# Twelve gate products of the merge moved into the attention of the second block

## The chip, the cores and the metric

The kernel is one program on one core of a Trainium2 chip. The metric is the device time of one execution in microseconds; lower is better. A profile of one execution goes with it: every instruction of the engines TensorE (PE), VectorE (DVE), ScalarE (ACT) and GpSimd (POOL), and the transfers that SyncE (SP) issues.

## What is computed

Two transformer blocks of two layers each over 256 tokens of width 1024, batch 1, all in float32. The change lies in the second block, whose layer is, cut to what matters:

```python
def hybrid_layer(x, norm_g, w_in, w_br_a, w_br_b, w_br_c, w_out, cos, sin):
    h = rmsnorm(x, norm_g)
    proj = h @ w_in                                    # 1024 x 8388
    (a_q, a_k, a_v, a_g, b_q, b_k, b_v, b_g, i_q, i_k, i_w,
     c_q, c_k, c_v, c_g, m_g) = jnp.split(proj, IN_OFFSETS, axis=-1)
    ya = moba_attention(...) * jax.nn.silu(a_g)        # 6 heads
    yb = dsa_attention(...) * jax.nn.silu(b_g)         # 6 heads, keys picked by the top 64 scores
    yc = dilated_mixture(...) * jax.nn.silu(c_g)       # 3 groups of 4 heads, one softmax over all
    gates = jax.nn.sigmoid(m_g).reshape(bsz, seq, 3, 1024)
    merged = (gates[:, :, 0] * (ya @ w_br_a)
              + gates[:, :, 1] * (yb @ w_br_b)
              + gates[:, :, 2] * (yc @ w_br_c))
    return x + merged @ w_out
```

## The kernel before

Every large product is done in three parts: a float32 weight is split on the chip into a leading part `wh` (ScalarE, L1085) and a rest `wl` (VectorE, L1367), and `product` (L609) issues three matmuls per 128x128 tile, in a one-pass format (L611 to L613). Weights come in units of 1 MB: SP loads them into a ring of three (`raw`), as soon as the rest of the unit three places earlier is made; `wh` and `wl` are rings of two, so the split of a unit waits until the products of the unit two places earlier are done. Each engine's order is written out by hand, and an engine runs its instructions in that order: whatever waits holds up all that stands behind it.

A layer of the second block runs norm2, proj2, gates2 (four units of gate columns), att2, merge2, wout2.

**att2** has 16 steps, in pairs (tokens 0 to 127, then 128 to 255; below "narrow" and "wide", since the second sees 256 keys): three pairs of kind A, three of kind B (with the picked mask, which needs `picks_done`), two of kind M (the three dilated groups side by side: 384 and 768 columns a head). In turn i of its loop, PE does `logits(i)` (L812, and L817 for the mask), `turn_probs(i-2)` (transposes of the probabilities, L832) and `values(i-3)` (L845). Between them a step goes through DVE (`shifts`: row maximum L1576 and L1578), ACT (`probs`: exponentials, L1163), DVE (`shares`: reciprocal, L1592), POOL (the scaling, L1946), PE (transposes), ACT (`keep_turned`, L1178). After a pair's `values`, DVE multiplies with the silu gate (`gate`, L1609, which counts `gated`), ACT and DVE split the result for the next product (`lead` L1189, `keep_mixed` L1602, which counts `mix_split`). The output bank in PSUM is taken again by a later pair's first `values` only when `gated` has counted. In step i, DVE does `shifts(i)`, `shares(i-1)`, `gate(i-4)`, `keep_mixed(i-5)`. Kind M writes its exponentials over the scores of the step two earlier, so ACT does `keep_turned(i-2)` ahead of `probs(i)` there.

**merge2** has four parts of 256 columns. In each, PE does three gate products (`gate_groups`: a 1 MB unit, 48 matmuls each), ACT takes each through a sigmoid into `mgate`, and then PE does the three branch products from one more unit (18, 18 and 12 matmuls), which DVE multiplies with the gates, adds up and splits (L1808, L1814, L1817, L1818; `merged_ready`). Each `group_done` lets ACT and DVE split a further unit (`split_ahead`).

**wout2** multiplies the merged rows with the output weights in two halves; the first needs the first two merged parts, the second the other two.

Of the kernel before, what the change touches and what calls it, by code (L numbers as in the profile page):

```python
# [7 lines left out]
ALU = mybir.AluOpType  # L8
# [64 lines left out]
MERGE_GATE = 5316  # L73

# [23 lines left out]
def build_program(nc, a, consts, out):  # L98
    ctx = ExitStack()
    with ctx:  # L100
# [32 lines left out]
        rope1 = sb("rope1", [P, NT, 128])  # L133
        rope2 = sb("rope2", [P, NT, 128])
        wmask = sb("wmask", [P, NT, SEQ])
        dftL = sb("dftL", [P, NT, 512])
        dftC = sb("dftC", [P, 2, P])
# [47 lines left out]
        mgate = work[:, 0:3072].rearrange("p (s g n) -> p s g n", s=2, g=3)  # L185
# [6 lines left out]
        TURN, OUT1, OUT2, BESIDE = (4, 5), (6, 6), (6, 7), 7  # L192
# [19 lines left out]
        def splits_beside(step, l):  # L212

            if step == "att2":
                return {3: (2, 0)}
            done = ada_slots(l) // 2 + 1
            return {done: (1, 1), done + 2: (2, 0)}
# [74 lines left out]
        merged_ready = sem("merged_ready")  # L292
        final_ready = sem("final_ready")
# [56 lines left out]
        def pairs_second():  # L350

            found = []
            for kind in "AB":
                for j in range(3):
                    for t in X:
# [3 lines left out]
                        found.append(dict(  # L359
# [15 lines left out]
            return found  # L375

        att, att_at = {}, dict(step=0, turn=0, exp=0, pair=0, gate=0)
        for step, l in program:
# [3 lines left out]
            for i, u in enumerate(steps):  # L382
# [73 lines left out]
        for step, l in program:  # L456
# [20 lines left out]
            if step == "gates2":  # L477
                for pieces in GATE_UNITS:
# [4 lines left out]
                    plan(loads, group_done, plan_count.next(group_done))  # L483
            if step == "merge2":
                for p in range(4):
                    for br in range(3):
                        c0 = MERGE_GATE + D * br + 256 * p
                        plan([(raw3(len(units), 256), kview(a["w_in_2"][l], 0, 8, c0, c0 + 256))],
                             group_done, plan_count.next(group_done))
# [101 lines left out]
        def _(pe):  # L591
# [121 lines left out]
            def narrow(u, k0, k1, rhs, free):  # L713

                b = WIDE[pj[0] % 5]
                pj[0] += 1
                o = bank(b)
                hi, lo = parts(split_of[u], 256)
                for f in range(2):
# [4 lines left out]
                mm.then_inc(group_done, 1)  # L724
                freed[b] = (free, c.next(free))
# [76 lines left out]
            def attention(steps, out_banks, beside=None):  # L802
# [33 lines left out]
                def values(u):  # L836

                    pe.wait_ge(probT_ready, u["turn1"])
                    at = out_banks[u["pair"] % 2]
# [9 lines left out]
                    if u["n"] == 1:  # L849
                        freed[at] = (gated, u["gate1"]) if out_banks is OUT2 else (mix_split, u["pair"] + 1)  # L850

                for i in range(len(steps) + 3):
                    if i < len(steps):
                        if steps[i]["kind"] == "B" and steps[i - 1]["kind"] == "A":
                            pe.wait_ge(picks_done, c.next(picks_done, 2))
                        logits(steps[i])
                    if beside:
# [1189 lines left out]
```

## Time and profile before

| what | us |
|---|---|
| median of three runs | 1742.49 (1736.54 to 1750.02) |
| the profiled execution | 1737.68, with a span of 1735.9 |
| PE busy | 1579.1 (91% of the span) |
| DVE, ACT, POOL busy | 946.0, 650.2, 265.3 |
| share of PE in the chain of work that ended last | 77% |
| q1 (all weights) | 232.86 MB, 41.7% of 16 engines' span |

A row of the windows gives a stretch (from:to in us from the span's start), its length, the busy time of PE, of PE's weight load (PEld), of DVE, ACT and POOL, each with the number of instructions, the granted clock, and the share and rate of the DMA engines. A busy share is an average; the stages differ. A matmul's recorded time overlaps the next one's, so the distance between starts is what counts in a row of matmuls. The granted clock stands as a share of full speed (1.00 is 2.4 GHz, 0.50 is 1.2 GHz).

### The profile page before, as it was taken

The numbers are of one execution on the slowest core, as the hardware profiler recorded it, in microseconds if no ns is written. First come the engines' busy times: TensorE is split into PE (matmuls) and PEld (weight loads), VectorE is DVE, ScalarE is ACT, GpSimd is POOL, SyncE is SP. The second block draws the span as 40 slices with busy tenths as digits, with TensorE's granted clock in tenths as the row PEclk, the third lists the DMA queues.
The fourth block names the chain that finished last, engine by engine and source line by source line (L and its number), as shares of the span: only waits on it lengthen the run. The fifth ranks groups of instructions, "written<-read, shape, count | busy, mean of one in ns | idle before, by whom it ended". The sixth has DMA issues, their size and how long they took to land.

```text
span 1735.9 us, 23533 instructions
## 1 busy us (share of the span) xinstructions
PE 1579.1 (91%) x9394; PEld 1291.8 (74%) x9394; DVE 946.0 (54%) x1332; ACT 650.2 (37%) x947; POOL 265.3 (15%) x230
## 2 busy tenths in 40 slices
PE   4999969999999997999889996999789989997997
PEld 2774538888888886855679996789479968875996
DVE  2634533545445457634366766788425667863464
ACT  2433442421121124334343334444533444454333
POOL 0215430100000001215200001120520012125000
PEclk8999999999999999999999998999889989988999
DMA  8328722222222222358245554456105545540352
GB/s 335 114 80 308 235 57 73 70 98 91 92 92 92 96 97 74 121 188 245 77 140 177 192 184 150 145 160 188 42 15 181 182 127 177 163 146 1 115 177 98
DMA packets 168671, 234.19 MB, mean 135 GB/s; under 512 B 8928, under 2 KB 116480, under 8 KB 168448
## 3 DMA queue, kind: packets, MB, share of 16 engines
q1 hardware_dynamic: 168576, 232.86, 41.7%
q8 instruction: 67, 1.10, 0.2%
q14 instruction: 28, 0.23, 0.0%
HBM read 231.79 MB, written 1.05 MB: 134 GB/s over the span
## 4 chain that ended last, share of the span: by engine, by line
PE 77%; DVE 8%; ACT 6%; POOL 4%; DMA 2%; issue 2%; SPq 0%; DVEq 0%; POOLq 0%; ACTq 0%
PE psum L611 21%; PE psum L613 21%; PE psum L612 21%; PE psum L812 3%; POOL work L1946 3%; DMA raw<-in_w_ada 2%; PE psum L628 2%; PE psum L832 2%; DVE wl L1367 2%; PE psum L845 2%; ACT wh L1085 1%; PE psum L817 1%; DVE smax L1576 1%; ACT scr L1072 1%; ACT scr L1069 1%
## 5 line engine op out<-in xcount | busy, mean ns | idle before, releaser
L1367 DVE TENSOR_TENSOR wl<-raw,wh 128x2048 fp32r<-128x2048 f32 (+1 forms) x170 | 384.4, 2261 | 332.9 <-ACT wh L1085 180.5
L611 PE MATMUL psum<-hTh,wh 128*128 128x256 f32 (+1 forms) x1376 | 425.8, 309 | 10.3 <-DVE hTl L1438 5.6
L612 PE MATMUL psum<-hTl,wh 128*128 128x256 f32 (+1 forms) x1376 | 424.4, 308 | 0.0
L613 PE MATMUL psum<-hTh,wl 128*128 128x256 f32 (+1 forms) x1376 | 424.3, 308 | 0.0
L611 PEld LDWEIGHTS psum<-hTh,wh 128*128 128x128 f32 x1376 | 263.7, 192 | 26.3 <-issue 4.4
L612 PEld LDWEIGHTS psum<-hTl,wh 128*128 128x128 f32 x1376 | 263.9, 192 | 12.9
L613 PEld LDWEIGHTS psum<-hTh,wl 128*128 128x128 f32 x1376 | 263.8, 192 | 12.5
L1085 ACT ACTIVATE wh<-raw 128x2048 fp32r<-128x2048 f32 (+2 forms) x108 | 202.4, 1874 | 153.8 <-PE psum L613 142.4
L1254 ACT ACTIVATE wh<-raw 128x2048 fp32r<-128x2048 f32 x62 | 118.9, 1917 | 364.5 <-PE psum L613 364.5
L611 PE MATMUL psum<-wh,hTh 128*128 128x512 f32 (+3 forms) x576 | 221.3, 384 | 11.4 <-DVE hTl L1438 6.6
L613 PE MATMUL psum<-wh,hTl 128*128 128x512 f32 (+3 forms) x576 | 218.7, 380 | 0.0
L612 PE MATMUL psum<-wl,hTh 128*128 128x512 f32 (+3 forms) x576 | 218.6, 379 | 0.0
L1946 POOL TENSOR_SCALAR work<-work,share 128x512 f32<-128x512 f32 (+4 forms) x136 | 167.9, 1246 | 288.9 <-DVE share L1592 288.7
L1895 POOL TENSOR_SCALAR ss<-ss 128x1 f32<-128x1 f32 x22 | 7.8, 354 | 948.1 <-ACT scr L1069 948.1
L611 PEld LDWEIGHTS psum<-wh,hTh 128*128 128x128 f32 x576 | 109.7, 190 | 34.6 <-issue 11.2
L1576 DVE TENSOR_REDUCE smax<-psum 128x2 f32<-128x1024 f32 (+3 forms) x68 | 61.9, 910 | 116.2 <-PE psum L817 76.0
L613 PEld LDWEIGHTS psum<-wh,hTl 128*128 128x128 f32 x576 | 109.5, 190 | 18.8
L612 PEld LDWEIGHTS psum<-wl,hTh 128*128 128x128 f32 x576 | 109.5, 190 | 18.0
L1163 ACT ACTIVATE work<-psum,shift 128x512 f32<-128x512 f32 (+4 forms) x136 | 75.2, 560 | 124.5 <-DVE shift L1578 76.4
L611 PE MATMUL psum<-wh,ffh 128*128 128x512 f32 x264 | 104.5, 396 | 0.0
L612 PE MATMUL psum<-wl,ffh 128*128 128x512 f32 x264 | 104.3, 395 | 0.0
L613 PE MATMUL psum<-wh,ffl 128*128 128x512 f32 x264 | 104.3, 395 | 0.0
(141 smaller groups left out, 1796.2 us busy)
## 6 DMA issues: line engine op xcount, KB each, us to landing
raw<-in_w_in SPq DMA_DIRECT2D x54, 1024.0 KB, 5.0
raw<-in_w_ada SPq DMA_DIRECT2D x48, 1024.0 KB, 6.3
raw<-in_w_gate SPq DMA_DIRECT2D x22, 1024.0 KB, 5.1
raw<-in_w_up SPq DMA_DIRECT2D x22, 1024.0 KB, 5.1
raw<-in_w_down SPq DMA_DIRECT2D x22, 1024.0 KB, 4.8
raw<-in_w_in SPq DMA_DIRECT2D x16, 768.0 KB, 4.4
raw<-in_w_out SPq DMA_DIRECT2D x8, 1024.0 KB, 5.0
raw<-in_w_out SPq DMA_DIRECT2D x16, 384.0 KB, 7.6
```

Source lines behind the costliest of these rows:

```text
L611: pe.matmul(o, left[0], right[0], start=first, stop=False)
L612: pe.matmul(o, left[0], right[1], start=False, stop=False)
L613: return pe.matmul(o, left[1], right[0], start=False, stop=last)
L628: mm = pe.matmul(o[32 * (k % 4):32 * (k % 4) + 32, :], csil[:, k, :], raw3(unit[0] + k // 4, 512)[:, k % 4, :], start=(k < 4), stop=(k > 4 ...
L812: mm = pe.matmul(o[:, x, g * nk:g * nk + nk], u["q"][g][x], u["k"][g][x], start=True, stop=True, skip_group_check=True)
L832: mm = pe.transpose(o[:, P * x:P * x + P], u["score"][:, f:f + P], ident[:, :])
L1085: act.activation(wh[:, w % SPLIT, 0:m], raw[:, u % RING, 0:m], ACT.Copy).then_inc(hi_ready, 1)
L1163: act.activation(u["score"][:, x * u["w"]:x * u["w"] + u["w"]], u["logits"][:, x, :], ACT.Exp, bias=shift[:, s, x:x + 1], scale=SCALE, acc ...
L1254: act.activation(wh[:, w % SPLIT, :], raw[:, u % RING, :], ACT.Copy).then_inc(hi_ready, 1)
L1367: dve.tensor_tensor(wl[:, w % SPLIT, 0:m], raw[:, u % RING, 0:m], wh[:, w % SPLIT, 0:m].bitcast(F32), ALU.subtract).then_inc(lo_ready, 1)
L1576: link(dve.tensor_reduce(smax[:, s, :], u["logits"], AX.X, ALU.max))
L1946: pool.tensor_scalar(p, p, share[:, i % 3, x:x + 1], None, ALU.mult).then_inc(prob_ready, 1)
```

## The change

The twelve gate products leave merge2 and run inside att2: `beside` (until now used in the first block only) becomes a generator `merge_gates`, which in the turns listed in `MERGE_AT` issues one whole product between the logits and the transposes. It writes PSUM bank 7. Bank 7 was the second of the two output banks of att2, which now has one (`OUT`, bank 6) for all pairs. ACT copies the product in the same turn, after its other work, into one of twelve places `mgate` that other stages do not use at the time, and splits the next unit; DVE makes the rest of that unit in the next turn, between `shifts` and `shares`. The twelve sigmoids run in merge2, in place, three ahead of each split. The kinds run A, M, B, and the branch products of a part A, C, B, with a wait for the attention's output at each branch of the first part. The att2 on PE no longer waits for the last copies of gates2.

```diff
+MERGE_AT = (0, 2, 4, 6, 7, 8, 9, 11, 13, 15, 16, 18)
+MERGE_BRANCHES = (0, 2, 1)
...
-        mgate = work[:, 0:3072].rearrange("p (s g n) -> p s g n", s=2, g=3)
+        constg = within("constg", "rope1", 0, [P, 2 * SEQ])
+        mgate = [resid[:, t, x:x + 512] for t in (2, 3) for x in (0, 512)]
+        mgate += [gates[:, 1, 0, x:x + 512] for x in (0, 512)]
+        mgate += [scr[:, 0, 512:1024], scr[:, 1, 0:512], scr[:, 1, 512:1024]]
+        mgate += [dftL[:, t, :] for t in range(NT)] + [constg[:, :]]
...
-        TURN, OUT1, OUT2, BESIDE = (4, 5), (6, 6), (6, 7), 7
+        TURN, OUT, BESIDE = (4, 5), 6, 7
...
-            return found
+            return found + last
...
+                    if step == "att2" and steps[i - 1 - u["n"]]["kind"] == "M":
+                        at = 2304 + 256 * u["n"]
...
+            if step == "att2":
+                for n in range(12):
+                    c0 = MERGE_GATE + D * (n % 3) + 256 * (n // 3)
+                    plan([(raw3(len(units), 256), kview(a["w_in_2"][l], 0, 8, c0, c0 + 256))],
+                         group_done, plan_count.next(group_done))
...
                 def values(u):

                     pe.wait_ge(probT_ready, u["turn1"])
-                    at = out_banks[u["pair"] % 2]
+                    at = OUT
                     if u["n"] == 0:
                         bank(at)
...
+            def merge_gates():
+
+                for i in range(19):
+                    if i in MERGE_AT:
+                        have_parts(unit[0])
+                        narrow(unit[0], 0, KC, lambda k: (hTh[:, k, 0:SEQ], hTl[:, k, 0:SEQ]), evac_act, BESIDE)
+                        unit[0] += 1
+                    yield
+                    yield
...
                 if step == "merge2":
-                    pe.wait_ge(mix_split, pairs_until("att2", l))
                     pj[0] = 0
                     for p in range(4):
-                        for br in range(3):
-                            gate_groups()
                         have_parts(unit[0])
-                        for k0, k1 in ((0, 3), (3, 6), (6, 8)):
+                        for br in MERGE_BRANCHES:
+                            k0, k1 = ((0, 3), (3, 6), (6, 8))[br]
+                            if p == 0:
+                                pe.wait_ge(mix_split, pairs_until("att2", l) - (5, 0, 3)[br])
                             narrow(unit[0], k0, k1, lambda k: mixT(k, 0, SEQ, True), evac_dve)
                         unit[0] += 1
...
                     if 0 <= i - behind < len(steps):
                         lead(i - behind)
+                    if second and i in MERGE_AT:
+                        act.wait_ge(group_done, c.next(group_done))
+                        act.activation(mgate[gate], ps[BESIDE], ACT.Copy).then_inc(evac_act, 1)
+                        gate += 1
+                        n_used[0] += 1
+                    if second:
+                        split_ahead()
...
                 if step == "merge2":
-                    pj[0] = 0
-                    act.wait_ge(pv_done, att["att2", l][-1]["step"] + 1)
                     for p in range(4):
-                        for k in range(3):
-                            if p >= 2 and k == 0:
-                                act.wait_ge(merged_ready, 4 * l + p - 1)
-                            evac_group(mgate[:, p % 2, k, :], (0, 512), ACT.Sigmoid, ring=WIDE)
-                            n_used[0] += 1
-                            split_ahead()
-                        pj[0] += 3
+                        for br in MERGE_BRANCHES:
+                            g = mgate[3 * p + br]
+                            act.activation(g, g, ACT.Sigmoid).then_inc(sigmoid_ready, 1)
                         c.next(group_done, 3)
                         c.next(evac_dve, 3)
                         n_used[0] += 1
...
                     if i < n:
                         shifts(i)
+                    if second:
+                        n_used[0] += i - 1 in MERGE_AT
+                        c.next(group_done, int(i - 1 in MERGE_AT))
+                        c.next(evac_act, int(i - 1 in MERGE_AT))
+                        split_ahead()
                     if beside:
                         next(beside, None)
                     if 0 <= i - 1 < n:
                         shares(i - 1)
...
-                        own(dve.tensor_tensor(x if br else m, o[:, :], mgate[:, p % 2, br, :], ALU.mult), evac_dve)
-                        if br == 2:
+                        dve.wait_ge(sigmoid_ready, c.next(sigmoid_ready))
+                        own(dve.tensor_tensor(x if n else m, o[:, :], mgate[3 * p + br], ALU.mult), evac_dve)
+                        if n == 2:
                             n_used[0] += 1
                             if p < 3:
                                 split_ahead()
```

The order on each engine at three places follows. A row is a line of the kernel, an instruction, its tiles and what it waits for; the lines of the changed kernel are shifted by 8 to 21 (L832 is L841 there, L845 is L854, L1163 is L1182, L1576 is L1596, L1609 is L1630).

PE in turns 4 and 5 of att2: transposes of step 2 (L832), values of step 1 (L845), logits of step 5 (L812), transposes of step 3, the first values of the second pair. Before:

```order
L832 MATMUL psum<-ident,work 128x128 [waits probT_ready,prob_ready]
L832 MATMUL psum<-ident,work 128x128
L845 MATMUL psum<-work,vals 64x128 [waits probT_ready]
L845 MATMUL psum<-work,vals 64x128 x3
L812 MATMUL psum<-qkT 128x256 [waits exp_done]
L812 MATMUL psum<-qkT 128x256
L817 MATMUL psum<-masks2r,identr 128x128 x2
L832 MATMUL psum<-ident,work 128x128 [waits probT_ready,prob_ready]
L832 MATMUL psum<-ident,work 128x128 x3
L845 MATMUL psum<-work,vals 64x128 [waits hT_ready,probT_ready]
```

The same place in the changed kernel, behind the third gate product, whose last two matmuls stand first:

```order
L620 MATMUL psum<-hTl,wh 128x256
L621 MATMUL psum<-hTh,wl 128x256
L841 MATMUL psum<-ident,work 128x128 [waits probT_ready,prob_ready]
L841 MATMUL psum<-ident,work 128x128
L854 MATMUL psum<-work,vals 64x128 [waits probT_ready]
L854 MATMUL psum<-work,vals 64x128 x3
L821 MATMUL psum<-qkT 128x256 [waits exp_done]
L821 MATMUL psum<-qkT 128x256
L826 MATMUL psum<-masks2r,identr 128x128 x2
L841 MATMUL psum<-ident,work 128x128 [waits probT_ready,prob_ready]
L841 MATMUL psum<-ident,work 128x128 x3
L854 MATMUL psum<-work,vals 64x128 [waits gated,probT_ready]
```

The gate product has come in ahead of the transposes, and the first values of the second pair wait for `gated` of the first pair, where they had a bank of their own.

DVE in turns 4 and 5 of att2, before, from the share of step 3 on (`mixv` is the first pair's output times its silu gate, the row that counts `gated`):

```order
L1592 RECIPROCAL share<-total 128x2 [waits exp_done]
L1576 TENSOR_REDUCE smax<-psum 128x2 [waits qk_done]
L1578 TENSOR_SCALAR shift<-smax 128x2 [waits dve_chain]
L1592 RECIPROCAL share<-total 128x2 [waits exp_done]
L1609 TENSOR_TENSOR mixv<-psum,scr 128x256 [waits pv_done]
```

The same in the changed kernel:

```order
L1612 RECIPROCAL share<-total 128x2 [waits exp_done]
L1596 TENSOR_REDUCE smax<-psum 128x2 [waits qk_done]
L1598 TENSOR_SCALAR shift<-smax 128x2 [waits dve_chain]
L1387 TENSOR_TENSOR wl<-raw,wh 128x2048 [waits hi_ready]
L1612 RECIPROCAL share<-total 128x2 [waits exp_done]
L1630 TENSOR_TENSOR mixv<-psum,scr 128x256 [waits pv_done,evac_act]
```

The rest of a weight unit, with its wait for ACT's leading part, now stands ahead of the share and of the multiplication that counts `gated`.

ACT at the start of att2, before (L1163 exponentials of steps 0 and 1):

```order
L1163 ACT_TABLE_LOAD
L1163 ACTIVATE work,total<-psum,shift 128x128 [waits shift_ready]
L1163 ACTIVATE work,total<-psum,shift 128x128
L1163 ACTIVATE work,total<-psum,shift 128x256 [waits shift_ready]
L1163 ACTIVATE work,total<-psum,shift 128x256
```

and in the changed kernel:

```order
L1182 ACT_TABLE_LOAD
L1182 ACTIVATE work,total<-psum,shift 128x128 [waits shift_ready]
L1182 ACTIVATE work,total<-psum,shift 128x128
L1230 ACTIVATE resid<-psum 128x512 [waits group_done]
L1103 ACTIVATE wh<-raw 128x2048 [waits group_done,unit_loaded1]
L1103 ACTIVATE wh<-raw 128x2048 [waits group_done,unit_loaded2]
L1182 ACTIVATE work,total<-psum,shift 128x256 [waits shift_ready]
```

Behind the first gate product ACT now copies it and splits two units, those of the second and the third product.

## Rows read from the trace of the kernel before

**Rows 1.** Windows: length, busy PE, PEld, DVE, ACT, POOL; PEclk; DMA. Three stages.

```profile
1213.57:1286.51 72.94, 56.46 (x361) 38.37 (x360) 25.86 (x70) 33.20 (x97) 34.20 (x32) 0.77 0.10 30
1286.51:1379.48 92.97, 92.50 (x769) 92.30 (x769) 48.38 (x38) 35.80 (x28) 0.00 (x0) 1.00 0.50 159
1541.34:1610.85 69.51, 53.33 (x360) 36.54 (x360) 25.89 (x70) 33.09 (x97) 34.10 (x32) 0.80 0.10 31
```

**Rows 2.** Timeline of PE (start, time, line, [idle before]): second wout2 half begins.

```profile
1385.71 0.50 PE L611 MATMUL psum<-wh,mmh 128*128 128x512 f32 x1 [0.48 <-DVE wl L1367]
```

**Rows 3.** Timeline of PE at full clock: values and logits, narrow and wide.

```profile
1242.37 0.66 PE L845 MATMUL psum<-work,vals 128*64 128x128 f32 x8
1242.96 0.70 PE L812 MATMUL psum<-qkT 64*128 64x256 f32 x4
...
1244.82 0.44 PE L845 MATMUL psum<-work,vals 128*64 128x128 f32 x4
1245.19 0.49 PE L812 MATMUL psum<-qkT 64*128 64x128 f32 x4
...
1245.98 0.49 PE L812 MATMUL psum<-qkT 64*128 64x128 f32 x4
...
1251.33 0.70 PE L812 MATMUL psum<-qkT 64*128 64x256 f32 x4
...
1252.39 0.70 PE L812 MATMUL psum<-qkT 64*128 64x256 f32 x4
...
1274.16 0.87 PE L832 MATMUL psum<-ident,work 128*128 128x128 f32 x6 [0.85 <-POOL work L1946]
1274.96 1.53 PE L845 MATMUL psum<-work,vals 128*64 128x128 f32 x24
```

**Rows 4.** Timeline of ACT: table load and copy of a gate product.

```profile
1292.61 1.28 ACT L1092 ACT_TABLE_LOAD   x1 [6.67 <-PE psum L613]
1293.90 0.60 ACT L1092 ACTIVATE work<-psum 128x512 f32<-128x512 f32 x1
```

**Rows 5.** Groups by line, 1212 to 1292 us (count, busy us, mean ns).

```profile
L1602 DVE TENSOR_TENSOR hTl<-mixv,hTh 128x256 fp32r<-128x256 f32 x8 | 3.6, 456 | 7.7 <-ACT hTh L1189 7.6
...
L1085 ACT ACTIVATE wh<-raw 128x2048 fp32r<-128x2048 f32 x1 | 1.9, 1902 | 0.0
```

**Rows 6.** Timeline of DVE: one part of merge2, first and last row.

```profile
1378.56 1.41 DVE L1808 TENSOR_TENSOR mval<-psum,work 128x512 f32<-128x512 f32 x2
...
1383.37 2.29 DVE L1367 TENSOR_TENSOR wl<-raw,wh 128x2048 fp32r<-128x2048 f32 x1
```

**Rows 7.** Chain of work in att2 (start, time): POOL's scalings, exponentials of kind M.

```profile
1217.38 1.21 POOL work L1946 x2
...
1222.18 3.15 POOL work L1946 x2
...
1248.94 1.24 ACT work L1163 x4
...
1255.63 1.88 ACT work L1163 x4
```

**Rows 8.** Timeline of PE: two shorter waits, in attention and ahead of merge2.

```profile
815.48 0.90 PE L832 MATMUL psum<-ident,work 128*128 128x128 f32 x3 [1.90 <-POOL work L1946]
...
1286.51 0.38 PE L611 MATMUL psum<-hTh,wh 128*128 128x256 f32 x1 [1.58 <-DVE hTl L1602]
```

**Rows 9.** Windows round three falls of the granted clock (columns as in 1).

```profile
1218.00:1235.50 17.50, 15.43 (x72) 9.86 (x72) 6.77 (x19) 8.76 (x29) 10.43 (x11) 0.51 0.20 62
...
1276.50:1279.50 3.00, 0.00 (x0) 0.00 (x0) 0.42 (x1) 0.00 (x0) 3.00 (x2) 1.00 0.00 0
1279.50:1283.00 3.50, 3.41 (x18) 2.79 (x20) 0.00 (x0) 1.65 (x3) 0.04 (x1) 0.53 0.00 0
...
815.50:819.00 3.50, 3.50 (x24) 3.12 (x24) 2.62 (x3) 3.48 (x8) 3.40 (x2) 0.51 0.06 15
```

**Rows 10.** Timeline of DVE: the rest that ran beside POOL's second scaling.

```profile
1222.01 2.27 DVE L1367 TENSOR_TENSOR wl<-raw,wh 128x2048 fp32r<-128x2048 f32 x1
```

More of the change, by code:

```diff
@@ L212, in splits_beside @@
         def splits_beside(step, l):
-            if step == "att2":
-                return {3: (2, 0)}
             done = ada_slots(l) // 2 + 1
@@ L350, in pairs_second @@
         def pairs_second():
-            found = []
+            found, last = [], []
             for kind in "AB":
@@ L711, in second_stream, with narrow @@
                     later.pop()()
-            def narrow(u, k0, k1, rhs, free):
-                b = WIDE[pj[0] % 5]
-                pj[0] += 1
+            def narrow(u, k0, k1, rhs, free, at=None, halves=(0, 1)):
+                b = WIDE[pj[0] % 5] if at is None else at
+                pj[0] += at is None
                 o = bank(b)
                 hi, lo = parts(split_of[u], 256)
-                for f in range(2):
+                for f in halves:
                     for k in range(k0, k1):
@@ L800, in _, with attention @@
             n_roped = [0]
-            def attention(steps, out_banks, beside=None):
+            def attention(steps, second, beside):
                 def logits(u):
@@ L849, in values @@
                     if u["n"] == 1:
-                        freed[at] = (gated, u["gate1"]) if out_banks is OUT2 else (mix_split, u["pair"] + 1)
+                        freed[at] = (gated, u["gate1"]) if second else (mix_split, u["pair"] + 1)
                 for i in range(len(steps) + 3):
                     if i < len(steps):
-                        if steps[i]["kind"] == "B" and steps[i - 1]["kind"] == "A":
+                        if steps[i]["kind"] == "B" and steps[i - 1]["kind"] != "B":
                             pe.wait_ge(picks_done, c.next(picks_done, 2))
                         logits(steps[i])
-                    if beside:
-                        next(beside, None)
+                    next(beside, None)
                     if 0 <= i - 2 < len(steps):
@@ L1021, in _ @@
                     pe.wait_ge(evac_act, c.now(evac_act))
-                    attention(att[step, l], OUT1, ada_beside(ADA_BESIDE[l]))
+                    attention(att[step, l], False, ada_beside(ADA_BESIDE[l]))
                     fourier(l)
                 if step == "gates2":
+                    ready2[0] = c.now(evac_act)
                     pj[0] = 0
@@ L1031, in _ @@
                     pe.wait_ge(tp_evac, c.now(tp_evac))
-                    pe.wait_ge(evac_act, c.now(evac_act))
-                    attention(att[step, l], OUT2)
+                    pe.wait_ge(evac_act, ready2[0])
+                    attention(att[step, l], True, merge_gates())
                 if step == "wout1":
@@ L1154, in attention @@
             def attention(steps, splits_at, second):
+                gate = 0
                 def probs(i):
@@ L1600, in keep_mixed @@
                     dve.wait_ge(mix_lead, u["pair"] + 1)
-                    o = mixv[:, u["pair"] % 2, :] if second else ps[OUT1[0]][:, 0:SEQ]
+                    o = mixv[:, u["pair"] % 2, :] if second else ps[OUT][:, 0:SEQ]
                     own(dve.tensor_tensor(lo, o, hi.bitcast(F32), ALU.subtract), mix_split)
@@ L1607, in gate @@
                     if u["n"] == 1:
+                        dve.wait_ge(evac_act, gsil_kept[0])
                         dve.wait_ge(pv_done, u["step"] + 1)
-                        own(dve.tensor_tensor(mixv[:, u["pair"] % 2, :], ps[OUT2[u["pair"] % 2]][:, 0:SEQ],
+                        own(dve.tensor_tensor(mixv[:, u["pair"] % 2, :], ps[OUT][:, 0:SEQ],
                                               gsil[:, u["chunk"], :], ALU.mult), gated)
@@ L1865, in _ @@
                 if step == "att2":
-                    dve.wait_ge(evac_act, c.now(evac_act))
-                    attention(att[step, l], True, splits_beside(step, l))
+                    gsil_kept[0] = c.now(evac_act)
+                    attention(att[step, l], True, {})
                 if step == "wout1":
@@ L1972, in _ @@
                     c.next(evac_act, 4)
-                if step == "merge2":
+                if step == "att2":
                     c.next(evac_act, 12)
```

36 lines of the change are left out of this document (13 added, 23 removed).

## Prediction

> **What bounds the kernel now.** I read the page first, then the windows by stage, then the timeline of PE inside the second block, then the chain of waits there. The page has PE busy for 91% of the span and in 77% of the chain that ended last, so time is won where PE waits, or where its clock is low. The windows show where that is [rows 1]. In merge2 PE is busy 92.50 of 92.97 us at clock 1.00: nothing to win, and its sixteen units (twelve gate products and four of branches, all of 48 matmuls) cost 92.5/16 = 5.78 us each. In att2 it is busy 56.5 of 72.9 us at a mean clock of 0.77, in layer 1 53.3 of 69.5 us at 0.80. So att2 has room for something dense, and merge2 has it.
>
> I measure a layer from the last matmul of gates2 (1213.57) to the first of the second wout2 half (1385.71, [rows 2]): 172.1 us; the other layer's att2 is 3.4 us shorter [rows 1], which gives 168.7.
>
> **PE's work at full clock.** Starts at clock 1.00 give it [rows 3]: narrow logits 0.79 (1245.19 to 1245.98), wide logits 1.06 (1251.33 to 1252.39), wide values 0.59, narrow values 0.37, a transpose 0.80/6 = 0.133, a value matmul of kind M 1.53/24 = 0.064. A pair of kind A or B is 0.79 + 1.06 + 0.59 + 0.37 + 6 x 0.133 = 3.6 us, six of them 21.7. A pair of kind M is 3 x (0.79 + 1.06) + 18 x 0.133 + 36 x 0.064 = 10.25, two 20.5. Attention is 42.2 us, the sixteen products 92.5, the first wout2 half 5.75 (1385.71 - 0.48 back to the end of merge2 at 1379.48, [rows 1, 2]). Together **140.4 us a layer**, before and after alike.
>
> Before, idle is 16.5 (att2) + 0.5 (merge2) + 0.5 (wout2) = 17.4 us in layer 0 and 17.1 in layer 1. The rest, 172.1 - 140.4 - 17.4 = 14.3 and 168.7 - 140.4 - 17.1 = 11.2 us, is what the low clock costs. So the most that could be won is 32 and 28 us.
>
> **What the change does to the waits.** I walked the order through, engine by engine, with these durations: copy of a product 0.60 [rows 4], `wh` 1.90 [rows 5], `wl` 2.28 [rows 6], copies and products of 128x256 about 0.4 (0.46 at most, [rows 5]), a hand-over 0.1. Most of the old waits of kinds A and B fall away behind 5.78 us of product. What is left or new, per layer:
>
> 1. Start, 3.2 us. ACT prepares only the first product ahead. The second's unit is split after the first product ends: 0.60 + 1.90 + 2.28 and three hand-overs, 5.05 us, while PE has logits of steps 1 and 2 for 1.85.
> 2. The single output bank, turn 5: 3.9 us. The first values of the second pair wait for `gated` of the first. DVE does that product behind the rest of a unit whose leading part ACT makes only after the turn-4 product: from its end, transposes 0.4, copy 0.4, copy of the product 0.6, `wh` 1.9, `wl` 2.3, share 0.2, gate 0.4, hand-overs 0.3, that is 6.5. PE has transposes, values, logits and transposes for 2.6. Behind the blocked values stand all further logits.
> 3. The same at turn 17 (last pair but one against the last): 3.6, and 0.9 for POOL just before. At the other pair borders either a product covers the wait (turns 7, 9) or DVE has no unit to split in that turn (11, 13, 15).
> 4. Kind M, 7.1 us: four logits wait for exponentials that must wait for transposes, and these now come after the product. For each: copy of the transposes 0.5 to 1.0, exponentials 1.24 or 1.88 [rows 7], less the values that PE still has: 1.25, 2.3, 1.5, 2.0.
> 5. Into merge2, 2.2 (1.58 before, [rows 8]). The last `gated` stands behind one more split on DVE; from the last product 0.6 + 1.9 + 2.3 + 0.4 + 0.4 + 0.4 with hand-overs 6.4 us, against values and the A and C branches for 4.2.
> 6. Merge2 becomes DVE's. A part is 4.8 us (1378.56 to 1383.37) and a unit's rest 2.3 [rows 6], against 5.78 of PE, and the first sigmoid comes 1.28 (table, [rows 4]) + 0.6 after attention. From the end of the last `lead`: 1.9 + 4 x 4.8 + 4 x 2.3 = 30.3 us to the rest that opens the second wout2 half. PE, which starts the first part's B branch 0.6 after that `lead`, has 2.2 + 3 x 5.78 + 5.75 = 25.3 us to do: 4.4 us of waits, in place of 0.5. The trace has no sigmoid from SBUF; I take the copy's 0.6, between 0.4 (128x256, [rows 5]) and 0.94 (half of the 1.88 for 2 x 768, [rows 7]). Only the first stands on the path, the others lie beside DVE.
>
> With 0.3 for transposes that wait for a copy: 3.2 + 3.9 + 4.5 + 7.1 + 2.2 + 4.4 + 0.3, **about 26 us of idle a layer**, against 17. DVE's thirteen rests and ACT's thirteen splits cost nothing where a product covers them (9.4 us a pair against some 6 of ACT and 5 of DVE); without that cover each is up to 2.3.
>
> **The clock.** A wait of 3 us brought a fall, which in rows of dense work lasts 3.5 us at half clock, so 1.75 us lost [rows 9]: 1276.50 to 1283.00. A wait of 1.90 brought one too (815.5), one of 1.58 did not [rows 8, 9]; merge2 behind it stands at 1.00 [rows 1]. Items 1, 2, 3 and 6 are sure to bring one; 6 and some of 2 differ by what is idle in it: 1.75 + 2.2 + 1.75 + 1.2. Of the 2 us waits of kind M I count half, with their long ones 2.1. Together 9 us a layer; 6.5 if only long waits count, 14 if falls last through attention's own matmuls as at 1218 to 1235 [rows 9].
>
> **Sum.** 140.4 + 26 + 9 = 175.4, against 172.1 and 168.7: +3.3 and +6.7, **+10 us**, made against the profiled execution (1737.7, of which 1735.9 are span), so 1748. The median of the three runs is 4.8 us higher; on it, **1752 us**. In general it is -8 + 2c for a clock loss of c: 0 gives -8, 14 gives +20, so this case holds 1734 to 1763.
>
> **A rule against the change.** POOL's second scaling took 3.15 us where the first took 1.21 [rows 7], and a `wl` of 2.27 began 0.17 before it [rows 10]: it stood still for the length of the rest, 1.9 us. The Trainium skill, page "SBUF — State Buffer", section "SBUF: two separate sides", says that VectorE with two SBUF inputs and GpSimd share one pair of ports by an exclusive lock, and the later one waits for the whole instruction; the trace agrees. One rest ran in the old att2; the new one has thirteen. In the order above each share is released behind the rest, so POOL starts after it, and walking through I find POOL done before each next rest; hence 0 in the sum. If each met a scaling whose transposes PE waits for, 13 x 1.9 = 25 us a layer.
>
> **Rivals.**
> - *The clock stays low through attention (slower).* Place: kind M and turns 5 and 17. Behind the falls stand attention's matmuls, and at 1218 to 1235 the clock stayed at 0.51 for 17.5 us though PE was busy 15.4 of them [rows 9]. Against it: a product every 9 us. If 35 us a layer run at half clock, c = 17.5: +27 us, 1769. It decides from c = 13 on.
> - *Products hold the clock and hide the bank (faster).* If `gated` came in time in turns 5 and 17 (ACT's `wh` started earlier than I have it), 7.5 us of idle go, with two of the falls, c about 2: 140.4 + 18.5 + 2 = 160.9, -11.2 and -7.8, so -19 us, 1723. For it: the room in att2 is real, 29 us of idle and clock. Against it: DVE's order has the rest ahead of the gate.
> - *Rests stop POOL (slower).* The lock above, on the path in half of the cases: +10 + 2 x 13 = +36, 1778. For it: the one scaling that met a rest stood still. Against it: the order.
>
> **How the numbers follow.** Forecast 0.55, clock rival 0.20, faster rival 0.20, POOL rival 0.05. One per cent is 17.4 us, about what a measurement of this kernel can tell from no change. The forecast's case is nearly all within it (0.50 same, 0.04 slower, 0.01 faster); the faster rival lies on the border (0.12 faster, 0.08 same); the clock rival is slower but for 0.01; POOL's is slower. So faster 0.13, same 0.59, slower 0.28. The range takes in both nearer rivals: 1723 to 1770; outside are the POOL rival, and the tails of the others, 2 in 10. The likeliest case alone: 1734 to 1763.
>
> **What would show it.** In the profile after: no wait of PE for POOL in A and B longer than 1 us but at the last; waits of values (L845, now L854) for DVE's `mixv` of 3 to 4 us, twice a layer; a first product's gap of 3.2 us for `wl`; waits of logits for ACT's exponentials of 1 to 2.5 us, four a layer; in merge2 DVE busy with hardly a gap and PE with 4 to 5 us of waits ahead of the second wout2 half. The granted clock of att2 should rise from 0.77 to above 0.9. If the waits for `mixv` are missing, step 2 is wrong and the time is near 1723; if the clock of att2 stays below 0.85, the clock term is too small.

## The result and the profile after

| kernel | median us (lowest to highest, runs) | ratio to before, 95% interval |
|---|---|---|
| before | 1743.07 (1736.54 to 1750.02, 8) | 1 |
| after | 1756.39 (1753.58 to 1763.69, 8) | 1.0081 [1.0062, 1.0101] |

The changed kernel is 0.8% slower, some 13 us. The forecast was 1752, +10, within one per cent. The profiled execution of after took 1763.7 us and is the longest of the eight; the one of before was among the short ones (1737.7). So the two traces differ by 26 us, twice what the medians differ by, and the clock term below has to be read with that in mind.

The head of the page and the shares of the chain that ended last:

```profile
span 1761.9 us, 23563 instructions
...
PE 1592.6 (90%) x9394; PEld 1307.8 (74%) x9394; DVE 944.4 (54%) x1332; ACT 661.0 (38%) x971; POOL 261.4 (15%) x230
...
PE 77%; DVE 8%; ACT 7%; issue 3%; POOL 2%; DMA 2%; SPq 0%; ACTq 0%; POOLq 0%; DVEq 0%
```

PE has exactly the work of before, recorded 13.5 us longer (1592.6 against 1579.1): the same matmuls at a lower clock. The waits of PE in the second block of layer 0 (1205 to 1400 us; us in total, times, longest):

```profile
PE psum L854 <- DVE mixv L1630: 8.0, 2, 4.5
PE psum L821 <- ACT work L1182: 6.5, 4, 2.2
PE psum L619 <- issue: 4.3, 1, 4.3
PE psum L619 <- DVE wl L1387: 3.0, 1, 3.0
PE psum L619 <- DVE hTl L1622: 1.8, 1, 1.8
PE psum L619 <- ACT dftL L1230: 1.3, 1, 1.3
PE psum L841 <- ACT work L1197: 0.6, 2, 0.3
```

They add up to 25.5 us (8.0 + 6.5 + 4.3 + 3.0 + 1.8 + 1.3 + 0.6); layer 1 has the same within 0.1. The row named "issue" is the wait ahead of the first wout2 half, for which the view names no releaser (item 6 below finds it). Before, the layer had 17.4.

Windows (columns as in [rows 1]): first the whole layer as the prediction measures it, both layers, then attention in both, then five of the seven stretches at half clock in layer 0.

```profile
1216.10:1398.53 182.43, 156.88 (x1155) 140.23 (x1154) 79.72 (x115) 75.96 (x138) 32.19 (x32) 0.89 0.32 101
1555.80:1736.15 180.35, 154.79 (x1154) 137.90 (x1153) 79.55 (x115) 75.97 (x138) 32.19 (x32) 0.91 0.31 100
...
1216.18:1366.00 149.82, 128.56 (x974) 114.04 (x974) 52.44 (x83) 62.52 (x124) 32.19 (x32) 0.89 0.30 94
1555.90:1705.00 149.10, 127.84 (x978) 113.13 (x978) 52.24 (x83) 62.65 (x124) 32.19 (x32) 0.91 0.30 95
...
1249.00:1259.50 10.50, 9.83 (x48) 8.62 (x49) 2.03 (x7) 0.42 (x1) 3.10 (x4) 0.51 0.32 102
1276.50:1283.00 6.50, 6.50 (x31) 5.59 (x32) 2.39 (x3) 2.31 (x3) 0.00 (x0) 0.50 0.01 3
1303.50:1307.00 3.50, 3.45 (x20) 2.92 (x22) 1.56 (x3) 3.50 (x8) 0.00 (x0) 0.52 0.00 0
1348.00:1355.00 7.00, 4.96 (x25) 4.66 (x26) 2.32 (x3) 0.42 (x1) 0.00 (x0) 0.51 0.47 149
...
1389.00:1396.00 7.00, 5.60 (x14) 4.42 (x15) 6.75 (x8) 0.00 (x0) 0.00 (x0) 0.51 0.37 140
```

The layers take 182.4 and 180.4 us, where they took 172.1 and 168.7: 22 of the 26 us. With 140.4 of work and 25.5 of waits the clock costs 182.4 - 140.4 - 25.5 = 16.5 us, and 14.5 in layer 1. So the products did not lift the clock as a whole: attention stands at 0.89 and 0.91 now, where att2 alone had 0.77 and 0.80, but merge2's gate products had 1.00 [rows 1] and now share attention's falls. Layer 0 has seven stretches at half clock, 41.5 us together, where it had three of 34.5; each begins in one of the waits or within 1 us of its end.

### The profile page after: what moved, and what is told of

Read it like the earlier page. It is cut to its first block, busy times and chain, and to the rows that moved or that the text cites. A ratio compares the mean times of both kernels' runs of the same rounds, so it can differ in the third digit from the quotient of the medians.

```text
span 1761.9 us, 23563 instructions
## 1 busy us (share of the span) xinstructions
PE 1592.6 (90%) x9394; PEld 1307.8 (74%) x9394; DVE 944.4 (54%) x1332; ACT 661.0 (38%) x971; POOL 261.4 (15%) x230
## 4 chain that ended last, share of the span: by engine, by line
PE 77%; DVE 8%; ACT 7%; issue 3%; POOL 2%; DMA 2%; SPq 0%; ACTq 0%; POOLq 0%; DVEq 0%
PE psum L619 21%; PE psum L620 20%; PE psum L621 20%; PE psum L821 3%; PE psum L854 2%; PE psum L636 2%; DVE wl L1387 2%; ACT wh L1103 2%; PE psum L841 2%; DMA raw<-in_w_ada 2%; PE psum L826 1%; ACT scr L1090 1%; ACT scr L1087 1%; POOL work L1967 1%; DVE roped L1562 1%
## 5 line engine op out<-in xcount | busy, mean ns | idle before, releaser
L619 PE MATMUL psum<-hTh,wh 128*128 128x256 f32 (+1 forms) x1376 | 434.6, 316 | 17.7 <-DVE wl L1387 6.6
L620 PE MATMUL psum<-hTl,wh 128*128 128x256 f32 (+1 forms) x1376 | 431.2, 313 | 0.0
L621 PE MATMUL psum<-hTh,wl 128*128 128x256 f32 (+1 forms) x1376 | 431.0, 313 | 0.0
L619 PEld LDWEIGHTS psum<-hTh,wh 128*128 128x128 f32 x1376 | 271.2, 197 | 35.3 <-issue 8.3
L620 PEld LDWEIGHTS psum<-hTl,wh 128*128 128x128 f32 x1376 | 271.2, 197 | 12.9
L621 PEld LDWEIGHTS psum<-hTh,wl 128*128 128x128 f32 x1376 | 270.8, 197 | 12.5
L619 PE MATMUL psum<-wh,hTh 128*128 128x512 f32 (+3 forms) x576 | 223.3, 388 | 11.2 <-DVE hTl L1458 6.4
L1967 POOL TENSOR_SCALAR work<-work,share 128x512 f32<-128x512 f32 (+4 forms) x136 | 163.9, 1218 | 419.0 <-DVE share L1612 418.9
L1596 DVE TENSOR_REDUCE smax<-psum 128x2 f32<-128x1024 f32 (+3 forms) x68 | 61.8, 909 | 179.2 <-PE psum L826 139.0
L619 PEld LDWEIGHTS psum<-wh,hTh 128*128 128x128 f32 x576 | 110.6, 192 | 35.1 <-issue 11.2
L1182 ACT ACTIVATE work<-psum,shift 128x512 f32<-128x512 f32 (+4 forms) x136 | 75.3, 562 | 123.3 <-DVE shift L1598 75.9
```

Source lines behind the costliest of these rows:

```text
L619: pe.matmul(o, left[0], right[0], start=first, stop=False)
L620: pe.matmul(o, left[0], right[1], start=False, stop=False)
L621: return pe.matmul(o, left[1], right[0], start=False, stop=last)
L1182: act.activation(u["score"][:, x * u["w"]:x * u["w"] + u["w"]], u["logits"][:, x, :], ACT.Exp, bias=shift[:, s, x:x + 1], scale=SCALE, acc ...
L1596: link(dve.tensor_reduce(smax[:, s, :], u["logits"], AX.X, ALU.max))
L1967: pool.tensor_scalar(p, p, share[:, i % 3, x:x + 1], None, ALU.mult).then_inc(prob_ready, 1)
```

## Experiments

All times stand beside runs of the kernel before on the same chip; a ratio is to before.

| run | median us | ratio, 95% interval |
|---|---|---|
| after | 1756.39 | 1.0081 [1.0062, 1.0101] |
| e1_gate_first | 1732.18 | 0.9925 [0.9901, 0.9949] |
| e2_two_ahead | 1750.70 | 1.0037 [1.0006, 1.0069] |
| e3_rest_last | 1731.42 | 0.9927 [0.9903, 0.9952] |
| e4_fill | 1747.26 | 1.0017 [0.9993, 1.0042] |
| e5_both | 1725.35 | 0.9871 [0.9837, 0.9905] |
| e6_both_fill | 1714.61 | 0.9827 [0.9785, 0.9869] |
| e7_before_fill | 1732.52 | 0.9925 [0.9904, 0.9946] |
| e8_early_sigmoid | 1722.01 | 0.9866 [0.9834, 0.9898] |

### e1_gate_first: is it DVE's order that holds the output bank?

```diff
                         c.next(evac_act, int(i - 1 in MERGE_AT))
+                        if 0 <= i - 4 < n:
+                            gate(i - 4)
                         split_ahead()
...
                     if second:
-                        if 0 <= i - 4 < n:
-                            gate(i - 4)
```

> One edit to the changed kernel: in DVE's turn of att2 the product that counts gated stands ahead of the rest of the weight unit, not behind it. Theory W (the single output bank waits behind the split, and the clock falls after each such wait): the two waits of the values for mixv (3.6 and 4.5 us a layer in the profile of the changed kernel) go, and the low clock behind them (10.5 and 7 us at half clock in layer 0). 16 us of idle and 8 to 16 us of clock: 24 to 32 us less than the changed kernel, ratio to before 0.990 to 0.995. Theory P (POOL's scalings are what holds PE): shares still stand behind the rest, nothing changes, 1.008. Theory C (the clock stays low whatever the waits): only the 16 us of idle go, about 0.999.

In the kernel after, the timeline of DVE in turn 5 (start, time; [idle before, releaser]) has the rest of a unit ahead of the multiplication `mixv` that frees the bank, and PE's row shows what that costs:

```profile
1246.83 2.29 DVE L1387 TENSOR_TENSOR wl<-raw,wh 128x2048 fp32r<-128x2048 f32 x1 [0.28 <-ACT wh L1103]
1249.04 0.16 DVE L1612 RECIPROCAL share<-total 128x2 f32<-128x2 f32 x1
1249.12 0.40 DVE L1630 TENSOR_TENSOR mixv<-psum,scr 128x256 f32<-128x256 f32 x1
...
1249.67 0.69 PE L854 MATMUL psum<-work,vals 128*64 128x128 f32 x4 [3.58 <-DVE mixv L1630]
```

In e1 `mixv` stands ahead of the rest (timeline of DVE):

```profile
1245.91 0.42 DVE L1630 TENSOR_TENSOR mixv<-psum,scr 128x256 f32<-128x256 f32 x1
1246.37 2.29 DVE L1387 TENSOR_TENSOR wl<-raw,wh 128x2048 fp32r<-128x2048 f32 x1
```

Of the 8.0 us of PE's waits for it 1.0 is left, and the wait for the last `hTl` is halved (waits of PE, layer 0):

```profile
PE psum L854 <- DVE mixv L1630: 1.0, 1, 1.0
PE psum L619 <- DVE hTl L1622: 0.9, 1, 0.9
```

The windows of both layers:

```profile
1215.62:1380.61 164.99, 147.38 (x1154) 132.17 (x1153) 80.19 (x115) 75.58 (x138) 32.20 (x32) 0.95 0.35 111
1537.79:1704.65 166.86, 149.25 (x1153) 134.13 (x1153) 80.25 (x115) 75.59 (x138) 32.19 (x32) 0.94 0.33 108
```

The median falls by 24 us against after (27 by the two ratios), with nothing but one multiplication moved ahead of the rest and the share in DVE's turn. Idle accounts for 2 x (7.0 + 0.9) = 15.8 of it; the other 8 to 11 are clock, since in layer 0 no fall follows in turns 5 and 17 any more. What is left, 25.5 - 7.9 = 17.6 us of waits, is what the kernel before had (17.4), and the clock now costs 165.0 - 140.4 - 17.6 = 7.0 us and 166.9 - 140.4 - 17.6 = 8.9, where it cost 14.3 and 11.2. So this is what the move is worth when it brings no more idle time: about 12 us (1732.2 against 1744.4).

### e2_two_ahead: the start

```diff
-                        split_ahead(1 if k == 3 else 2)
+                        split_ahead()
...
-                        split_ahead(1 if n == 3 else 2)
+                        split_ahead()
```

> One edit to the changed kernel: at the end of gates2, ACT and DVE split two units ahead instead of one, so that the second gate product is ready when the first ends. Theory W: the wait of 3.0 us ahead of the second product goes in each layer, and the fall of the clock behind it (3.5 to 7 us at half clock): 6 us of idle and 3 to 7 of clock, ratio to before 1.002 to 1.004. If the start is instead held by the shares that stand behind the first rests, the wait moves to the transposes of step 0 and the ratio stays at 1.008.

ACT and DVE now prepare two products ahead of attention. PE's wait of 3.0 us for `wl` is gone, and where a fall had followed it the window of e2 is at full clock:

```profile
1226.00:1233.00 7.00, 7.00 (x59) 6.04 (x58) 2.70 (x8) 4.65 (x12) 3.01 (x4) 1.00 0.48 152
```

The other waits stay (8.1 us for `mixv` among them). The median is 5.7 us below after, about the 2 x 3.0 of idle, and by the two ratios it is 7.7, which leaves at most 2 us for the clock; the intervals of the two ratios just overlap, so the size is less certain than the trace.

### e3_rest_last: do the rests stop POOL?

```diff
-                        split_ahead()
                     if beside:
...
                             keep_mixed(i - 5)
+                        split_ahead()
```

> One edit to the changed kernel: in DVE's turn of att2 the rest of the weight unit stands last, behind share, gated and keep_mixed. As in the run with gated first, the bank's waits go; but now POOL's scaling is released just ahead of the rest, so that the two run at the same time. Theory W: equal to the run with gated first, 0.990 to 0.995, since PE comes for the probabilities later than POOL ends either way. Theory P: POOL stands still for each rest, up to 2 us at each of 13 rests a layer, of which PE would see perhaps half: 20 to 30 us slower than the run with gated first, 1.002 to 1.012.

The rest now stands last in the turn, right behind the share that releases POOL, so the two can meet. POOL's scalings by shape in the second block of layer 0, count, busy time and mean, in after:

```profile
L1967 POOL TENSOR_SCALAR work<-work,share 128x768 f32<-128x768 f32 x4 | 9.0, 2250 | 17.8 <-DVE share L1612 17.8
L1967 POOL TENSOR_SCALAR work<-work,share 128x128 f32<-128x128 f32 x12 | 7.1, 602 | 67.0 <-DVE share L1612 67.0
L1967 POOL TENSOR_SCALAR work<-work,share 128x384 f32<-128x384 f32 x4 | 4.9, 1243 | 23.5 <-DVE share L1612 23.5
```

and in e3:

```profile
L1967 POOL TENSOR_SCALAR work<-work,share 128x768 f32<-128x768 f32 x4 | 10.4, 2614 | 14.6 <-DVE share L1612 14.6
L1967 POOL TENSOR_SCALAR work<-work,share 128x128 f32<-128x128 f32 x12 | 10.9, 921 | 63.4 <-DVE share L1612 63.4
L1967 POOL TENSOR_SCALAR work<-work,share 128x384 f32<-128x384 f32 x4 | 7.7, 1931 | 20.5 <-DVE share L1612 20.5
```

POOL's total rises by 10 us a layer (42.2 against 32.3 with the fourth shape, 128x256). The means mix two cases. In e3 two narrow scalings take 1.19 us together where no rest has begun ahead of the second, and 3.02 where the second of them begins while a rest runs (timeline of POOL; that rest runs from 1245.42 for 2.29 us):

```profile
1235.92 1.19 POOL L1967 TENSOR_SCALAR work<-work,share 128x128 f32<-128x128 f32 x2 [3.95 <-DVE share L1612]
...
1245.16 3.02 POOL L1967 TENSOR_SCALAR work<-work,share 128x128 f32<-128x128 f32 x2 [3.61 <-DVE share L1612]
```

So the stop is there, though seven of the layer's 32 scalings meet it, not all. PE never waits for it, since a product of 5.78 us lies between the scaling and the transposes that need it: e3's waits are those of e1, and so is its time. The Trainium skill's rule on the shared ports (page "SBUF — State Buffer", section "SBUF: two separate sides"), by which the later of the two waits for the whole instruction, agrees with this row of POOL. On DVE's side the trace shows less than that: a rest that began at 1276.80, 0.27 us behind a scaling of 2.3 us, took 2.88 in place of 2.29. In after no scaling of the layer runs beside a rest, and all have their undisturbed durations. Whether the stop costs time is decided by the cover.

### e4_fill: idle time or clock?

Dummy matmuls that nothing reads fill three of the four waits of 3 us or more; they take no wait away.

```diff
+FILL = {5: 26, 17: 32}
...
+                    if second and i in FILL:
+                        fill(0, FILL[i])
                     if 0 <= i - 3 < len(steps):
                         values(steps[i - 3])
...
+                if i == 2:
+                    fill(5, 22)
```

> The changed kernel with matmuls that compute nothing used (128x256, written to a bank that is overwritten later) in three of PE's waits of each layer: 22 ahead of the second gate product (wait of 3.0 us), 26 and 32 ahead of the values of turns 5 and 17 (3.6 and 4.5 us), each a little shorter than the wait at 0.12 us a matmul. The waits stay as long as they are, only PE isn't idle in them. If the clock falls because PE is idle in these waits, the falls behind them go (3.5, 10.5 and 7 us at half clock in layer 0): 8 to 10 us a layer less, ratio to before 0.996 to 0.999. If the clock is low for another reason (attention's own matmuls), the ratio stays at 1.008 or rises a little.

The windows of e4 from the fill ahead of turn 5's values and of turn 17's, which held the falls of 10.5 and 7 us in after:

```profile
1246.00:1260.00 14.00, 12.88 (x103) 10.75 (x100) 2.29 (x5) 3.80 (x7) 2.06 (x3) 1.00 0.24 75
1345.00:1358.00 13.00, 11.17 (x95) 10.60 (x93) 3.48 (x4) 4.10 (x5) 0.00 (x0) 1.00 0.33 92
```

Those falls are gone, and with the same dependences the ratio goes from 1.0081 to 1.0017, about 11 us. So of what e1 and e2 win at these places, about a third is not the wait but the clock behind it (by the ratios 11 of 35 us, by the medians 9 of 30). That is less than the 8 to 10 us a layer that were expected, and the ratio lies above the expected 0.996 to 0.999. The falls behind the unfilled waits (kind M, wout2) stay, and a wait of 1.39 us in kind M, behind which after had no fall, has one in layer 0 of e4:

```profile
1283.00:1289.50 6.50, 6.50 (x27) 4.98 (x28) 2.80 (x3) 0.94 (x1) 0.00 (x0) 0.50 0.01 3
```

### e5_both and e6_both_fill: repairs together, and the clock with them

e5 is e1 and e2 together. e6 adds dummy matmuls ahead of the logits of turns 8 to 10 (kind M) and ahead of wout2.

```diff
+FILL = {8: 12, 9: 7, 10: 9}
...
+                        if second and i in FILL:
+                            fill(TURN[steps[i - 2]["turn0"] % 2], FILL[i])
                         logits(steps[i])
...
                 if step == "wout2":
+                    fill(5, 30)
```

> The two edits together on the changed kernel: gated ahead of the rest on DVE, and two units split ahead at the end of gates2. Alone they took 1.6% and 0.4% off the changed kernel. Theory W: the waits are at different places of the layer and each brings its own fall of the clock, so the gains add up: 0.9925 + 1.0037 - 1.0081 = 0.988, between 0.985 and 0.991. If the clock had one common cause, or if the start only shifts a wait, it stays at 0.9925.

> The version with both edits, and in each layer matmuls that compute nothing used in four of the waits that are left: 12, 7 and 9 ahead of three logits of kind M (waits of 2.2, 1.4 and 1.7 us) and 30 ahead of wout2 (wait of 4.3 us), at 0.12 us each, written to a bank that is overwritten later. If idle is what brings the falls of the clock there (3.5 us each in kind M, 7 us at wout2), 3 to 6 us a layer come off the version with both edits: 0.004 to 0.007 lower ratio. If falls in kind M come from attention's small matmuls, only wout2's goes: 0.002 to 0.003 lower. If the fill is late, up to 2 us a layer are lost: 0.002 higher.

e5 gains what its parts gain: 1.0081 less 0.0156 (e1) and 0.0044 (e2) is 0.988, and it measures 0.987. In e6 the layer from the first logits to wout2 stands at 0.98, with two short falls left in it (one in layer 1):

```profile
1215.45:1367.84 152.39, 145.17 (x1188) 131.47 (x1187) 74.63 (x110) 75.50 (x138) 32.19 (x32) 0.98 0.36 115
```

At 1714.61 us it is the fastest of all, 1.7% under before and some 2.5% under after by the two ratios. Its gain over e5, 0.0044, is at the low end of what was expected, and the two intervals overlap (four and six runs), so its size is less certain than the clock in the trace.

### e7_before_fill: the clock in the kernel before

The same device in the kernel before: dummy matmuls in att2's waits, nothing moved.

```diff
+FILL_LOGITS = {0: 5, 2: 5, 13: 13, 14: 12, 15: 5}
+FILL_TURNS = {2: 5, 4: 9, 6: 4, 8: 4, 17: 20}
```

> The kernel before, with matmuls that compute nothing used in the waits of PE in att2: 5 ahead of the first and third logits, 5, 9, 4, 4 ahead of four transposes for which POOL is late, 13, 12 and 5 ahead of three logits of kind M, 20 ahead of the last transposes, at 0.12 us each, about as long as the waits. The waits stay, PE isn't idle in them. The prediction put 14.3 and 11.2 us a layer down to the low clock in this att2 (34.5 and 27.5 us at half clock). If idle brings the falls, most of it comes back: 12 to 22 us, ratio 0.988 to 0.993. If attention's own matmuls are what keeps the clock low (they were 15.4 of 17.5 us of a stretch at 0.51), it stays within 0.998 to 1.003.

Attention of layer 0, which had 0.77 [rows 1]:

```profile
1218.55:1290.00 71.45, 62.18 (x486) 46.98 (x486) 24.33 (x66) 31.20 (x96) 34.49 (x32) 0.95 0.08 26
```

With the waits filled the clock is up, so idle brought most of the falls there and not attention's own matmuls. The ratio of 0.9925 is that of e1: some 13 us can be had from the old order by work that nobody needs, without moving a product. What the move gives beyond that is the difference to e6, 18 us, with both repairs.

### e8_early_sigmoid: does the sigmoid hold merge2?

e5, with the table load and the first part's three sigmoids in turn 17 of att2.

```diff
+                    if second and i == 17:
+                        for br in MERGE_BRANCHES:
+                            act.activation(mgate[br], mgate[br], ACT.Sigmoid).then_inc(sigmoid_ready, 1)
```

> The version with both edits, and the table load and the three sigmoids of the merge's first part in turn 17 of att2, when the last exponentials are done, not behind the last lead. Theory: merge2 is DVE's chain, 30 us from the last lead, of which 1.9 us is the wait for the first sigmoid; with the sigmoids ready DVE starts 1.5 us earlier a layer, PE's wait ahead of wout2 shrinks from 4.3 to 2.8 us, and the fall behind it may become shorter: 3 to 6 us in all, ratio 0.002 to 0.0035 below that of the version with both edits. Rival: the first part's branch B then holds DVE instead (its product ends about 2.7 us after the last lead), and half of it is gained.

PE's wait ahead of wout2 was expected to shrink to 2.8 us; it stayed at 4.3, and the time cannot be told from e5's. The wait for the first sigmoid, expected at 1.9 us, stands in after (DVE's first multiplication of merge2, 1.54):

```profile
1366.19 1.42 DVE L1829 TENSOR_TENSOR mval<-psum,resid 128x512 f32<-128x512 f32 x2 [1.54 <-ACT resid L1349]
```

But e5, on which e8 is built, has none: there the multiplication follows DVE's last `hTl` without a gap. DVE's rows of the first part in e5:

```profile
1352.63 0.42 DVE L1622 TENSOR_TENSOR hTl<-mixv,hTh 128x256 fp32r<-128x256 f32 x1
1353.08 1.42 DVE L1829 TENSOR_TENSOR mval<-psum,resid 128x512 f32<-128x512 f32 x2
...
1357.64 2.29 DVE L1387 TENSOR_TENSOR wl<-raw,wh 128x2048 fp32r<-128x2048 f32 x1 [1.33 <-ACT wh L1103]
```

and in e8:

```profile
1343.35 1.42 DVE L1833 TENSOR_TENSOR mval<-psum,resid 128x512 f32<-128x512 f32 x2
...
1347.91 2.29 DVE L1391 TENSOR_TENSOR wl<-raw,wh 128x2048 fp32r<-128x2048 f32 x1 [1.33 <-ACT wh L1103]
```

Both have 4.56 us between the first multiplication and the rest, and the same 1.33 of waiting for ACT's `wh`, which itself waits for the end of the part's last branch on PE. So in e5 the sigmoid does not open the chain: PE's branches, `wh` and then DVE's row of work do. What it costs in after no run takes away; after's trace has the same 1.33 us of waiting for `wh` behind the 1.54, so an earlier sigmoid would most likely have met that wait instead.

## Why the prediction was right, point by point

- **PE's work** of 140.4 us a layer is unchanged, as said; all that changed are waits and clock.
- **Item 1** (start): 3.0 measured for 3.2. **Item 2** (bank, turn 5): 3.6 for 3.9. **Item 4** (kind M): 6.5 for 7.1, four waits. **Item 5**: 1.8 for 2.2. **Item 6**: 4.3 for 4.4. The walk through the written order, with durations of the trace of before, holds to 0.6 us in each of these, and e1 and e2 show items 2, 3 and 1 by taking their causes away. The sum of the waits is 25.5 for 26, the same in both layers, but that it agrees so well is partly luck: these five items came 1.6 us short together, and a wait that is in no item (1.3, below) and 0.3 more for transposes made up for it.
- **Item 6's place and opening.** 4.3 came for 4.4, but it is another wait than the one forecast. It lies ahead of the first wout2 half, not of the second. DVE works with hardly a gap to the rest at 1393.69, as said (timeline of DVE in after):

```profile
1384.77 2.29 DVE L1387 TENSOR_TENSOR wl<-raw,wh 128x2048 fp32r<-128x2048 f32 x1
...
1389.61 0.69 DVE L1829 TENSOR_TENSOR mval<-psum,constg 128x512 f32<-128x512 f32 x1
...
1393.69 2.29 DVE L1387 TENSOR_TENSOR wl<-raw,wh 128x2048 fp32r<-128x2048 f32 x1
```

  The rest for the first half is done at 1387.06, but PE starts at 1390.40, 0.1 us behind the end of the multiplication of 1389.61; e5 and e8 have the same 0.1. By the kernel's text that multiplication frees the PSUM bank which the first half takes: the twelve branch products go round five banks, the eleventh comes to the first of the five again, and wout2 starts with that one. So PE waits for a bank, which the walk did not have. No run takes this wait away. The sum came out by luck: at full clock the first half would end at 1390.40 + 5.75 = 1396.15, and the rest that the prediction had as the opener ends at 1395.98.
- **Item 3** (turn 17): 4.5 for 3.6 + 0.9, but by luck. The wait for `mixv` alone is 4.5, and there was no wait for POOL. Besides, in no item, the product of turn 16, right behind turn 15's, waits 1.3 us for ACT's copy of bank 7, which the walk had not looked at because it treated the products' own bank as free:

```profile
1338.19 0.36 PE L619 MATMUL psum<-hTh,wh 128*128 128x256 f32 x1 [1.26 <-ACT dftL L1230]
...
1350.04 0.70 PE L854 MATMUL psum<-work,vals 128*64 128x128 f32 x4 [4.47 <-DVE mixv L1630]
...
1390.40 0.77 PE L619 MATMUL psum<-wh,mmh 128*128 128x512 f32 x1 [4.29 <-issue]
```

  The rows are of PE's timeline in after: the wait for the bank's copy, the second wait for `mixv`, and item 6's, ahead of the first wout2 half.
- **The clock** was the mis-sized term: 9 us a layer forecast, 16.5 and 14.5 in the profiled execution. The count of falls was near (four, and a little over one for kind M; seven and six came), but they were priced at about 3.5 us of half clock each. The seven of layer 0 last 3.5, 10.5, 6.5, 3.5, 7, 3.5 and 7 us, 5.9 on average. For the median, the prediction's -8 + 2c equals +13 at c = 10.7, so by this estimate that execution had a heavier share of clock than the usual one. Among the eight runs the two at a granted clock of 0.947 and 0.949 took 1763 us, the six at 0.954 to 0.959 took 1754 to 1757.
- **The rest of the 26 us** between the two traces, 4.0, lies outside the changed stages. At one place of the first block that the change does not touch, a wait of 1.81 us was followed by 3.5 us of half clock in before, and one of 1.77 by 10 in after. A second wait comes soon behind in both, 1.30 and 1.67 us; in after it lies inside the stretch at half clock, so the two places are alike but not equal. Timeline of PE and the window, first of before, then of after:

```profile
825.80 1.97 PE L832 MATMUL psum<-ident,work 128*128 128x128 f32 x8 [1.81 <-POOL work L1946]
```

```profile
825.50:829.00 3.50, 3.20 (x20) 2.87 (x22) 2.71 (x5) 3.50 (x8) 3.23 (x3) 0.53 0.00 0
```

```profile
825.13 1.40 PE L841 MATMUL psum<-ident,work 128*128 128x128 f32 x8 [1.77 <-POOL work L1967]
```

```profile
826.00:836.00 10.00, 8.33 (x53) 6.61 (x53) 2.95 (x4) 4.89 (x13) 7.13 (x4) 0.50 0.34 107
```

- **The rivals.** The clock rival (c = 17.5) came near in the profiled execution and not in the median. The faster rival's condition, `gated` in time, is e1, which the change does not fulfil; its time of 1723 was too low (e1: 1732), mainly since it took c as 2 where e1 has 7.0 and 8.9. POOL's rival falls with e3, even for an order that does bring some rests and scalings together.
- **What would show it**: most waits came as named; the second one for `mixv` was longer (4.5 for 3 to 4), the last one for POOL did not come, and merge2's lay ahead of the first wout2 half. The granted clock of attention came to 0.89 in layer 0, just short of the 0.9 that was asked, and to 0.91 in layer 1.

What stays open is why one wait brings 3.5 us of half clock and another of the same length 7 or 10.5; no run isolates it. Nor does a run show what the new order of the kinds (A, M, B) does by itself.

## What to carry to other kernels

Here, putting dense work into a stage full of waits lifted the clock of that stage, but gained time only when the new work's helpers did not stand ahead of what releases the old work: one DVE multiplication moved ahead (e1) turned +0.8% into -0.75%. So before moving a product, walk the helper engines' order and ask which release stands behind each new instruction, and whether its own output bank, and that of the work behind it, is free. And price a wait of PE with its fall, not by its length alone; filling it with matmuls that nobody reads (e4, e7) tells what the clock's share is, and can be kept (e6).

## What the hardware showed that was not expected

- Waits of 1.7 to 2.2 us on PE were followed by 3.5 to 10 us at half clock, and a place that the change does not touch differs between the two traces. The longest executions of after are those with the lowest mean granted clock (0.947 and 0.949: 1763 us; 0.954 to 0.959: 1754 to 1757).
- Matmuls that write a bank nobody reads kept the clock at 1.00 through waits of 3 to 4.5 us (e4), and were worth time in three different orders of the work (e4: 11 us, e7: 13 us; e6 against e5 11 by the medians, 8 by the ratios, with overlapping intervals).
- POOL's scalings that begin while a rest of DVE runs stand still (two narrow ones 3.02 us for 1.19; the means by shape rise from 602 to 921 and from 1243 to 1931 ns), with no effect on the time.
